# Half a unit of filler ahead of, instead of behind, each pair of attention scores

## What was changed

The two parts of the loop body change places. Nothing changes in odd slots, which issue no scores, nor in the three slots behind the last scores.

```diff
             for g in range(NS + SK):
+                for unit, half in FILL.get(g, ()):
+                    unit_part(unit, half)
                 if g < NS and g % 2 == 0:
                     scores(g)
                     scores(g + 1)
-                for unit, half in FILL.get(g, ()):
-                    unit_part(unit, half)
                 if g >= SK:
                     values_sum(g - SK)
```

## The computation

```python
h = rmsnorm(x, norm1_g) * (1 + sc1) + sh1            # x: 2048 x 1024 per core
q, k, v, glu, gates = split(h @ w_in)                # 512, 512, 512, 1024, 2048 columns
# attention: 4 heads, each with two score maps of 64 columns, causal, bias by distance
p1 = softmax(mask(q1 @ k1.T / 8 + bias)); p2 = softmax(mask(q2 @ k2.T / 8 + bias))
a  = rmsnorm((p1 - lam * p2) @ v, attn_sub_g) * (1 - lam_init) @ w_o_attn
# convolution: 31 taps, depthwise
u  = silu(layernorm(conv(u_lin * sigmoid(u_gate)) + conv_b)) @ w_o_conv + b_o_conv
x  = x + gt1 * ((sigmoid(g_attn) * a + sigmoid(g_conv) * u) @ w_out)
```

## The kernel as it stood

| | |
|---|---|
| time, median of 3 runs | 1060.88 us (1060.65 to 1063.74) |
| profiled execution: time, span of its slowest core | 1059.78 us, 1058.2 us |
| spans of the 8 cores | 1052.3 to 1058.2 us |
| TensorE (PE) matmul busy | 981.2 us, 93% |
| VectorE (DVE) busy | 584.0 us, 55% |
| ScalarE (ACT) busy | 456.3 us, 43% |
| GpSimd (POOL) busy | 279.6 us, 26% |
| exponentials, line 733 | 144, 139.5 us busy |
| granted TensorE clock by core | 0.993 to 0.998 of full |

### One profiled run, no edit

How to read it: one execution, slowest core, us unless ns; L and a number is a source line. 1 busy time by engine, 2 the same in 40 slices (tenths; PEclk the granted TensorE clock), 3 DMA queues, 4 the chain that set the end, 5 groups by cost and what they waited for, 6 DMA issues and landing times.

```text
span 1058.2 us, 19090 instructions; the slowest of 8 cores (1052.3 to 1058.2 us)
## 1 busy us (share of the span) xinstructions
PE 981.2 (93%) x6452; PEld 546.6 (52%) x6452; DVE 584.0 (55%) x1044; ACT 456.3 (43%) x887; POOL 279.6 (26%) x427
## 2 busy tenths in 40 slices
PE   0299998998999899999999999999999999999996
PEld 0154554555555444444444444444888444445886
DVE  5584457466455568567787744444346443343336
ACT  0582877877787456444436111111572111111221
POOL 0141526537167700011021111110333111110123
PEclk9999999999999999999999999999999999999999
DMA  9995270521162453599693398996596687780445
GB/s 297 324 228 50 32 85 12 74 41 30 33 66 34 71 65 60 83 235 240 157 199 72 33 141 132 142 141 80 78 115 139 113 107 100 99 104 8 56 56 160
DMA packets 151456, 113.56 MB, mean 107 GB/s; under 512 B 63552, under 2 KB 135488, under 8 KB 151360
## 3 DMA queue, kind: packets, MB, share of 16 engines
q0 software_dynamic: 104224, 47.19, 40.3%
q1 hardware_dynamic: 47040, 64.88, 21.9%
q10 hardware_dynamic: 96, 0.26, 0.1%
HBM read 140.62 MB, written 8.39 MB: 141 GB/s over the span
## 4 chain that ended last, share of the span: by engine, by line
PE 81%; DMA 6%; DVE 4%; issue 3%; SPq 3%; ACT 2%; POOL 0%; DVEq 0%; ACTq 0%; POOLq 0%
PE ps L645 14%; PE ps L649 14%; PE ps L662 11%; PE ps L598 5%; PE ps L469 5%; PE ps L625 5%; PE ps L476 5%; PE ps L522 5%; PE ps L552 4%; PE ps L500 3%; PE ps L424 3%; PE ps L613 3%; PE ps L578 2%; PE ps L484 2%; DMA mem<-x 2%
## 5 line engine op out<-in xcount | busy, mean ns | idle before, releaser
L645 PE MATMUL ps<-mem 128*128 128x512 bf16 x704 | 166.3, 379 | 1.7 <-DMA mem<-w_ffn_in 1.4
L649 PE MATMUL ps<-mem 128*128 128x512 bf16 x704 | 166.3, 379 | 0.0
L836 ACT ACTIVATE mem<-ps 128x512 f32<-128x512 f32 x88 | 52.5, 597 | 258.8 <-PE ps L645 252.1
L733 ACT ACTIVATE mem<-ps 128x1024 bf16<-128x1024 f32 (+1 forms) x144 | 139.5, 976 | 50.4 <-PE ps L500 32.0
L662 PE MATMUL ps<-mem 128*128 128x256 bf16 x1408 | 154.2, 273 | 3.7 <-DVE mem L1175 2.1
L662 PEld LDWEIGHTS ps<-mem 128*128 128x128 bf16 x1408 | 137.6, 98 | 20.8 <-issue 4.9
L1169 DVE SCALAR_TENSOR_TENSOR mem<-mem,ps 128x512 f32<-128x512 f32 x88 | 60.5, 687 | 135.9 <-ACT mem L836 135.8
L645 PEld LDWEIGHTS ps<-mem 128*128 128x128 bf16 x704 | 68.7, 98 | 84.8 <-issue 3.5
L649 PEld LDWEIGHTS ps<-mem 128*128 128x128 bf16 x704 | 68.9, 98 | 83.1
L522 PEld LDWEIGHTS ps<-mem 128*128 128x128 bf16 x1088 | 72.6, 98 | 44.8 <-issue 15.8
L522 PE MATMUL ps<-mem 128*128 128x129 bf16 x1088 | 85.2, 221 | 7.2 <-ACT mem L717 5.4
(11 more groups left out here) (123 smaller groups left out, 1330.7 us busy)
## 6 DMA issues: line engine op xcount, KB each, us to landing
mem<-w_ffn_in POOLq DMA_DIRECT2D x44, 512.0 KB, 9.5
mem<-x SPq DMA_DIRECT2D x32, 512.0 KB, 10.5
mem<-w_adaT SPq DMA_DIRECT2D x32, 512.0 KB, 7.1
mem<-w_adaT SPq DMA_DIRECT2D x8, 1024.0 KB, 17.1
mem<-w_in POOLq DMA_DIRECT2D x32, 256.0 KB, 9.0
out<-mem SPq DMA_DIRECT2D x62, 128.0 KB, 2.2
mem<-w_ffn_out POOLq DMA_DIRECT2D x16, 384.0 KB, 11.4
mem<-w_ffn_out POOLq DMA_DIRECT2D x16, 320.0 KB, 10.3
```

Source lines behind the costliest of these rows:

```text
L645: I = e.matmul(bank(ba), lhsT=w[:, kc, fi * 128:(fi + 1) * 128], rhs=H2T[:, kc, sl], start=(kc == 0), stop=(kc == 7))
L649: I = e.matmul(bank(bu), lhsT=w[:, kc, 256 + fi * 128:256 + (fi + 1) * 128], rhs=H2T[:, kc, sl], start=(kc == 0), stop=(kc == 7))
L733: e.activation(out=PT[g % 4][:, :, 0:n], in_=two_banks(g)[:, :, 0:n], func=AF.Exp, scale=0.125).then_inc(ac_p.sem, ac_p.up(g))
```

## Forecast, written ahead of the run

TensorE was taken to bound the attention, so only waits could move the end. Scores' waits -7.5, first pair -0.9 and late copies at odd chunk ends +4 gave -4.4 us, so 1056.5 us, range 1051 to 1062.

## On the chip

New time over old: 1.0020, so close to no change.

The change made the kernel slower by a little: 1063.92 us against 1062.41 us, medians of 14 runs each; ratio 1.0020, interval 1.0011 to 1.0028, so about 2.1 us. (The ratio leaves out the three of these 28 runs in which the cores of one die ran slower as a whole; the medians are over all of them.) 1056.5 us had been forecast, and the range ended at 1062.

What follows compares the result with a forecast made beforehand.

Steps and rivals of the forecast that it cites:

- TensorE bounds the attention, so only waits can move the end: Attention: TensorE at nine tenths or more in nearly every slice, no work added or removed, so only waits change the time.
- The waits of the second scores of a pair: Odd scores waiting for ScalarE's late second exponential: 7.5 of 9.0 us of stalled weight loads expected back.
- The first pair of scores: Start of the attention: a half unit runs while the first pair waits for its evicted queries, 0.9 us gained.
- The first sums behind odd chunk ends: 15 odd chunk ends: later exponentials delay ScalarE's copy and the next sum by 0.3 us each; 4 us lost.
- The strongest way to a slower kernel: Late copies cost 0.5 us each (7.5 us), scores' stalls return only 3 us: near 1065 us; chance of slower 0.16.

## Review

### Why the prediction was wrong

**The main cause.** Among the half units put in front of the scores, those of the convolution can themselves wait: their first half needs the GLU's output, which transfers bring across partitions. In front of the scores that wait holds the scores, their exponentials and the next sums behind it. On one core TensorE's wait for the last such transfer grew from 2.24 to 3.43 us, ScalarE idled 5.31 us behind it in one piece where it had idled 0.89 and 2.49, and an earlier place that had not waited began to; the two places cost 1.3 and 1.4 us. With only the convolution's half units put back behind the scores, the kernel took 0.9996 of its time before, where the full change took 1.0020: about 2.5 us returned. With only these 16 of the 72 units in front it took 1.0031. With TensorE kept busy in its longest waits, so that its clock stays whole, the full change took 1.0001 and the order with the convolution put back 0.9971, so by the ratios having these units in front cost 0.30%, 3.2 us, apart from the clock.

**The second cause is the clock.** TensorE was granted half its clock (1.2 of 2.4 GHz) for 3.4 us behind its longest waits: four times in the attention over the eight cores of the profiled execution before, behind idle stretches of 1.8 to 2.2 us, and twelve times after, at least once on each core, behind 2.0 to 3.4 us. In the attention with the convolution put back, cores with one such stretch took 253.4 to 253.7 us and cores with two 255.0 to 255.2, so one cost about 1.5 us (0.7 to 1.0 us on the one core of the kernel before that had a single one). Keeping TensorE busy with matmuls of no use in just the three longest waits removed every one of them and took the change from 1.0020 to 1.0001 of the time before. The same done to the kernel before took it to 0.9988, so by the ratios the clock's part of the change's loss is the difference of these two returns, 0.19% less 0.12%, and 0.13%, 1.4 us, stays when the clock is held equal. The intervals of these ratios are about 0.1% to either side, and in the traces the attention with the clock held equal is only about 0.8 us longer. So which of the two holds the larger part of the 2.1 us is not settled.

The Trainium skill, page "TensorE: Matmul & The Clock Gate", section "What's actually happening", says that throttled is the default state and activity releases it; the traces agree so far, since matmuls in the waits alone kept the clock at 1.00. Its section "Terms" puts the penalty at the throttled time times the share of pulses withheld, an estimate of 3.4 x 0.5 = 1.7 us; the 1.5 us above are near it.

**Point by point.**

- "TensorE bounds the attention, so only waits can move the end": nearly right. TensorE is at nine tenths or more in eight of the eleven slices of the page there, but its clock could move the end as well, and the list of waits was short. It held the waits of scores and sums and none of the half units that change places with them. This is the step that failed: the half unit was put in front as if it never waited, at no cost, and the two places where it waits for a transfer cost 2.7 us on one core. A thing moved to the front brings its own waits along. The kernel's code names this one, and the wait of 2.2 us for a transfer could be read in the profile before.
- The waits of the second scores of a pair, for ScalarE's exponentials, would shrink by 7.5 of 9.0 us: right in kind, too large in size. Summed over the pairs of one core that came out shorter it was 4.6 us. Idle weight loads had been taken for a standing engine: on the core where the 9.0 us were read, the time in which TensorE itself stood ahead of scores for an exponential was 1.7 us.
- The first pair of scores would hide a half unit, 0.9 us: it did, 0.9 us.
- The first sums behind odd chunk ends, which wait until ScalarE has copied the chunk's sums out, would lose 4 us by a later copy: right in kind, about half of it, 1.3 us, and 0.6 more at the one odd end whose wait for the copy was the longest. Three even chunk ends, which had not been counted, lost 1.0.
- These three, the even ends among them, give -2.6 us instead of the forecast -4.4. The rest was not in the sum: transfers +2.7, one stretch at half clock +1.5, the last sum of all +0.6; in all +2.2 on that core.
- The strongest way to a slower kernel was named as those late copies. It came out slower, but not by them alone: the kernel with the convolution put back still waits 7.9 us for copies on one core (the change 9.5, the kernel before 5.4), and runs at 0.9996. With its longest waits filled as well it runs at 0.9971, where the kernel before with its waits filled runs at 0.9988: a gain of 1.8 us from the order, of the 4.4 that were forecast.

The convolution's units are also the last filler of the attention, so putting them back moved the last scores as well: the last sum of all waits 1.25 us, before, for the bias to be multiplied in on VectorE, 1.85 with the change, and 1.25 again with the convolution put back and the waits filled. That is the 0.6 us. What stays open is how the loss splits between order and clock, and why the transfers are issued later against TensorE's work.

### What to carry to other kernels

Before a piece of filler is put in front of work on which other engines depend, ask what the filler itself waits for: only filler whose inputs have surely arrived belongs there, and filler that follows a transfer belongs behind. Look at the granted clock of each core behind TensorE's longest waits; where it is halved there, a few matmuls of no use in the wait can give back as much as a new order of the work (here 0.12 to 0.25% against 0.17%). And the time is that of the slowest core: with the change that was the core with the most and longest such stretches (1064.1 us), in the kernel before a core with one (1058.2 us), just ahead of one with three (1057.9 us).

### What the runs showed that I had not expected

Idle weight loads are not a standing TensorE. Two pairs in a steady part of the attention, timeline of core 1 before:

```profile
192.23 0.33 PEld L500 LDWEIGHTS ps<-mem 64*128 64x128 bf16 x8
192.77 0.55 PEld L476 LDWEIGHTS ps<-mem 128*128 128x128 bf16 x4 [0.21 <-issue]
```

and after:

```profile
194.10 0.33 PEld L500 LDWEIGHTS ps<-mem 64*128 64x128 bf16 x8 [0.42 <-issue]
194.64 0.46 PEld L522 LDWEIGHTS ps<-mem 128*128 128x128 bf16 x8 [0.21 <-issue]
...
197.38 0.28 PEld L500 LDWEIGHTS ps<-mem 64*128 64x128 bf16 x8 [0.42 <-issue]
```

The scores' 64-row weight loads now stand 0.42 us behind each half unit of 128-row matmuls, in nearly every pair, which makes up most of the 32.5 us that they stand still on this core (9.7 us before). Yet the pair takes 3.28 us here (194.10 to 197.38), and took 3.29 us before (192.23 to 195.52 in the timeline's matmuls): the half unit's matmuls (193.14 to 194.17 in the first of the two pairs) were running meanwhile.

Also, the kernel before, which in its profiled execution had no stretch at half clock in the attention on six of its eight cores, gained 0.12% from 25 matmuls of no use in its three longest waits. The order with the convolution put back gained 0.25% (0.9996 to 0.9971) from 26.
